# Hybrid decoder step: earlier key and query roots, down products with one wait per input tile, first two normed heads ahead of a low split

## The edit

On ScalarE, the root of a key or query sum is taken after the split of a weight slab and ahead of the wait for the next product. On TensorE, a wait for the copy of w1 tile 8 is added at the place where the end of the key and query sums is waited for. In the down products, the wait for all 11 hidden tiles becomes one wait ahead of each tile's block in the first of the eight products, and the wait for the modulation (second half only) moves to the second product. On VectorE, the norms of the first two GLA heads come ahead of the low split of a branch slab. The rows and sizes of all operations are as before.

```diff
--- before.py
+++ after.py
@@ -1364,6 +1364,8 @@
                         pe.wait_ge(sem("mod_made"), 2 * l + 2)
                         pe.wait_ge(sem("qk_made"), upto("qk_made", l, 5))
                         products_read(pe, "qk", l)
+                        p, u = psj(jobs["w1", l], OPEN - 1)
+                        pe.wait_ge(acc_free[p], u + 1)
                         values_turned()
                         new_decay()
                     if 12 <= k < 20:
@@ -1487,12 +1489,13 @@
                         blocks([(sl, b, Hh[:, b, :], Hl[:, b, :], p, b == 0, b == KT - 1,
                                  before if b == 0 else None, acc_full[p]) for b in range(KT)])
                         next_modulation(EARLY + e * EXP_SLABS + k)
-                    pe.wait_ge(sem("hid_made"), upto("hid_made", l, (e + 1) * FE))
-                    if e:
-                        pe.wait_ge(sem("mod_made"), 4)
                     for m in range(KT):
                         p = free_pair(j0, e * 30 + 2 * FE + m)
+                        if e and m == 1:
+                            pe.wait_ge(sem("mod_made"), 4)
                         for k in range(FE):
+                            if m == 0:
+                                pe.wait_ge(sem("hid_made"), upto("hid_made", l, e * FE + k + 1))
                             bi = m * FE + k
                             if bi % KT == 0:
                                 sl, before = slab_ready(s0, 2 * FE + bi // KT, e * FE)
@@ -1736,10 +1739,16 @@
                     link(act.activation(lt[:], la[:], ACT.Abs))
                     link(act.activation(lt[:], lt[:], ACT.Exp, scale=-1.0))
 
+                def root_taken(i):
+                    p = take(jobs["qk", l], i)
+                    act.activation(two(qrt[:, i, :]), pair(p), ACT.Sqrt, bias=eps[:], scale=1.0 / HD).then_inc(acc_free[p], 1)
+
                 def w1_tile(k):
                     if l == 0 and 0 < k <= 8 and k % 2 == 0:
                         first_row(1 + k // 2)
                     split_high(base["w1", l], k)
+                    if 4 <= k < OPEN:
+                        root_taken(k - 4)
                     if k == 11:
                         decay_exps()
                     if 13 <= k:
@@ -1807,9 +1816,6 @@
                         w1_tile(k)
                     else:
                         w3_tile(k - W1)
-                    if 4 <= k < OPEN:
-                        p = take(jobs["qk", l], k - 4)
-                        act.activation(two(qrt[:, k - 4, :]), pair(p), ACT.Sqrt, bias=eps[:], scale=1.0 / HD).then_inc(acc_free[p], 1)
                     if k == OPEN:
                         act.wait_ge(sem("vt_done"), upto("vt_done", l, 1))
                         act.activation(vtok[:].rearrange("p a b -> p (a b)"), ps[:, 6, :], ACT.Copy).then_inc(sem("vtok_made"), 1)
@@ -2564,10 +2570,10 @@
 
                 s0, j0 = base["br", l], jobs["br", l]
                 for mp in range(4):
-                    split_low(s0, mp)
                     if mp == 0:
                         group_normed(0)
                         group_normed(1)
+                    split_low(s0, mp)
                     if mp in (1, 2):
                         group_normed(mp + 1)
                         group_low(mp - 1)
```

## The program it belongs to

```python
def _rms(x, g):
    y = x32 * lax.rsqrt(jnp.mean(x32 * x32, axis=-1, keepdims=True) + EPS)
    return (y * g.astype(jnp.float32)).astype(x.dtype)

def _mixer(h, w_in, q_g, k_g, ...):
    z = h @ w_in
    ...
    q = _rms(qa.reshape(b, s, N_HEADS, HEAD_DIM), q_g)
    k = _rms(ka.reshape(b, s, N_KV, HEAD_DIM), k_g)
    ...
    g_out = _rms(g_out, gn_g).reshape(b, s, GV_W).astype(h.dtype) * jax.nn.silu(rb)
    merged = jax.nn.sigmoid(gate_a) * (a_out @ wpa) + jax.nn.sigmoid(gate_b) * (g_out @ wpb)
    return merged @ w_out, ...

def _swiglu(h, wg, wu, wd):
    return (jax.nn.silu(h @ wg) * (h @ wu)) @ wd
```

## Where the time went without the edit

| | before |
|---|---|
| time, median of 3 runs | 1831.71 us (1830.5 to 1836.29) |
| span of the profiled execution | 1831.2 us (its own time was not recorded apart from the three runs) |
| TensorE matmuls (PE) | 1757.4 us busy, 96%, 13625 instructions |
| VectorE (DVE) | 958.4 us busy, 52% |
| ScalarE (ACT) | 731.0 us busy, 40% |
| GpSimd (POOL) | 120.5 us busy, 7% |
| DMA | 196 GB/s over the span |
| mean granted TensorE clock | 0.977 |
| chain of work that ended last | PE 81%, DMA 6%, DVE 5%, issue 4%, ACT 3% |

### Its profile

One profiled execution on the slowest core, in us unless ns is written; L12 is line 12 of the kernel. 1 busy time (PEld: TensorE's weight loads), 2 busy tenths in 40 slices (PEclk: granted clock), 3 DMA queues, 4 the chain that ended last, 5 costly groups with the idle time before them and its releaser, 6 DMA issues.

```text
span 1831.2 us, 33829 instructions
## 1 busy us (share of the span) xinstructions
PE 1757.4 (96%) x13625; PEld 1576.1 (86%) x13625; DVE 958.4 (52%) x1526; ACT 731.0 (40%) x1157; POOL 120.5 (7%) x166
## 2 busy tenths in 40 slices
PE   6999999999999999999999999998799999999998
PEld 4888999998998999998988999997787986885976
DVE  4267461565332332333567461565677771663877
ACT  3346532533222122222446633431556651543564
POOL 1000010001010010000000010000200000000030
PEclk8999999999999999999999999998899999999999
DMA  9932242543867664222422232512967876969886
GB/s 375 386 109 85 87 143 94 203 156 113 301 217 248 235 217 147 93 82 81 158 77 83 84 141 98 201 70 82 358 232 295 289 253 261 359 225 390 313 301 245
DMA packets 96422, 361.24 MB, mean 197 GB/s; under 512 B 12212, under 2 KB 12244, under 8 KB 94480
## 3 DMA queue, kind: packets, MB, share of 16 engines
q1 hardware_dynamic: 65952, 241.07, 36.1%
q0 software_dynamic: 30320, 118.04, 17.8%
HBM read 309.75 MB, written 49.32 MB: 196 GB/s over the span
## 4 chain that ended last, share of the span: by engine, by line
PE 81%; DMA 6%; DVE 5%; issue 4%; ACT 3%; SPq 1%; DVEq 0%; POOL 0%; ACTq 0%
PE ps L734 48%; PE ps L1002 8%; PE ps L871 7%; PE ps L1001 3%; PE ps L1064 2%; DMA raw<-weights 2%; DMA g<-gates 2%; PE ps L906 2%; PE ps L950 1%; DMA first_ada<-weights 1%; SPq L521 1%; DMA more<-weights 1%; PE ps L1302 1%; ACT scb L1783 1%; PE ps L866 1%
## 5 line engine op out<-in xcount | busy, mean ns | idle before, releaser
L734 PE MATMUL ps<-Hh,wh 128*128 128x260 f32 x2080 | 604.4, 291 | 9.4 <-ACT qrt L1812 5.3
L734 PE MATMUL ps<-Hl,wh 128*128 128x260 f32 x2080 | 592.9, 285 | 0.0
L734 PE MATMUL ps<-Hh,wl 128*128 128x260 f32 x2080 | 591.8, 285 | 0.0
L734 PEld LDWEIGHTS ps<-Hh,wh 128*128 128x128 f32 x2080 | 396.9, 191 | 29.6 <-issue 28.8
L734 PEld LDWEIGHTS ps<-Hh,wl 128*128 128x128 f32 x2080 | 397.2, 191 | 0.0
L734 PEld LDWEIGHTS ps<-Hl,wh 128*128 128x128 f32 x2080 | 396.8, 191 | 0.2
L1965 DVE TENSOR_TENSOR wl<-raw,wh 128x1024 fp32r<-128x1024 f32 x168 | 205.4, 1223 | 338.4 <-ACT wh L1527 338.1
L1527 ACT ACTIVATE wh<-raw 128x1024 fp32r<-128x1024 f32 x168 | 177.1, 1054 | 217.8 <-PE ps L734 214.4
L1002 PE MATMUL ps<-XE,wh 128*128 128x512 f32 (+3 forms) x384 | 119.5, 378 | 6.7 <-DVE wl L2109 5.1
L734 PE MATMUL ps<-hidh,wh 128*128 128x260 f32 x352 | 101.4, 288 | 4.8 <-issue 3.2
L734 PE MATMUL ps<-hidl,wh 128*128 128x260 f32 x352 | 99.4, 282 | 0.0
(11 more groups left out here) (492 smaller groups left out, 2907.7 us busy)
## 6 DMA issues: line engine op xcount, KB each, us to landing
raw<-weights SPq DMA_DIRECT2D x243, 512.0 KB, 4.2
more<-weights SPq DMA_DIRECT2D x192, 512.0 KB, 6.9
ada<-weights POOLq DMA_DIRECT2D x16, 1536.0 KB, 8.0
slots<-nothing POOLq DMA_DIRECT2D x28, 704.0 KB, 12.8
first_ada<-weights POOLq DMA_DIRECT2D x8, 2048.0 KB, 13.4
gates<-stage POOLq DMA_DIRECT2D x32, 260.0 KB, 2.6
first_ada<-weights SPq DMA_DIRECT2D x16, 512.0 KB, 16.2
g<-gates POOLq DMA_DIRECT2D x2, 3120.0 KB, 12.3
```

The source lines that it names most:

```text
L734: mm = pe.matmul(out, w, v[:, cols], start=first and q == 0, stop=last and q == 2)
```

## On the chip

The edit saved 1.1% of the run time.

| | before | after |
|---|---|---|
| time, median | 1833.48 us (4 runs, 1830.5 to 1836.29) | 1813.66 us (4 runs, 1809.34 to 1814.46) |
| ratio | 1 | 0.989, 95% interval 0.9875 to 0.9906 |
| span of the profiled execution | 1831.2 us | 1812.1 us (its own time 1813.67 us) |
| TensorE matmuls | 1757.4 us busy, 96% | 1754.3 us busy, 97%, still 13625 instructions |
| VectorE, ScalarE busy | 958.4, 731.0 us | 958.5, 730.8 us |

A forecast was written before the change was run, and what follows sets the result against it. TensorE, busy 96% of the span, was taken to bound every touched stage. Idle time of 5.3 + 4.8 + 2.9 = 13.0 us plus 2 us overlap gave 15 us, less about one for DMA: 1817.5 us, range 1813 to 1823.

The forecast's parts named there:

- TensorE's own gaps: Stages the change touches: TensorE bounds each, so only idle time just before its products counts, 13.0 us in sum.
- the pipeline's overlap: At each of the ten gaps, the pipeline also loses its overlap: 0.2 us a gap, 2 us in all.
- The roots: After key or query sums: an earlier root frees the bank pair in time, removing 5.3 us, 4.3 in the second layer.
- The down products: First down block: ten blocks of six matmuls run during waits for the last hidden tile and modulation, removing 4.8 us.
- The head scales: Second pair's scales: wait for VectorE, behind a 1.2 us low split and its ScalarE wait, goes; 2.9 us, two layers.
- the term for each gap: At each of ten closed gaps: its idle time plus an estimated 0.2 us of lost pipeline overlap.
- a denser TensorE that is granted less: TensorE's clock: less granted, 0.4% more time would give 1839 us; chance of slower by over 0.3%, any cause, 0.02.
- The new wait: Delayed low split on VectorE: its slab is due about two slabs later, so it should cause no new wait.
- The deduction of about one microsecond: Later stages: waits for DMA may take back about one of the 15 us gained.

## Afterwards

### Why the prediction was right, and where its sum was short

The forecast was 1817.5 us, with 1813 to 1823; measured were 1813.66 us against 1833.48 before, ratio 0.989 (0.9875 to 0.9906). A gain of 14 us was forecast and 19.8 us came (19.1 between the two spans), so the time lies only 0.7 us inside the range: the range held, but the sum lacked a term, the clock behind the head scales.

**The main cause, TensorE's own gaps, was right.** It was argued that TensorE sets the pace wherever the change acts, so that each wait taken off it passes to the end. The change took no work away: VectorE and ScalarE stayed at 958 and 731 us busy. It closed ten gaps ahead of TensorE's products, which made those places 14.8 us shorter from instruction to instruction; the forecast had 13.0 us of idle time and 2 us for the pipeline's overlap. The 2 us came out (14.8 less 13.0 is 1.8), but with some luck: they were estimated from a first matmul's duration of 0.36 us against a steady distance of 0.13 us between starts, and the steady duration is 0.28 us.

**The roots** were put at 5.3 us of idle time, 6.5 with the overlap. They measured 1.17 us in the first layer and 5.54 us in the second, 6.7 us; with the roots alone the kernel took 1823.3 us against 1832.7, of which part was clock elsewhere.

**The down products** were put at 4.8 us, 5.2 with the overlap, since ten blocks of matmuls would cover the last hidden tile. They measured 1.69 and 3.41 us, 5.1 us; with them alone the kernel took 1825.7 us against 1832.7. The reading that the second half also waited for the modulation was right and could have been stronger: in a run of the changed kernel that put the modulation's wait back ahead of the first product of that half (and, in another stage, the old order of the head norms), while the hidden tiles were still waited for one by one, the 3.2 us were back in full.

**The head scales were mis-sized: 2.9 us of idle time forecast, 3.3 with the overlap; 5.8 us found.** The step that failed is the term for each gap, its idle time and 0.2 us of overlap, which takes what follows the gap to run as before. In each layer, TensorE's wait of 1.4 to 1.5 us for the two norms was followed, about one microsecond later, by 3.4 us at half clock, and the products there lost another 1.4 us. With the norms moved ahead and nothing else changed, the kernel took 1826.9 us against 1832.7 (ratio 0.9968, 0.9955 to 0.998), and the granted clock over the next 6 us rose from 0.72 to 1.00 in both layers. With one norm moved, which left steps of 0.33 and 0.68 us, the clock was full as well; with the old order put back in the changed kernel it was 0.72 again in both layers. The prediction looked at the clock only as a way to lose, by a denser TensorE that is granted less; it was the other way round.

**The new wait.** The late low split was said to cause none. It did not come late for its slab, but it holds back the freeing of a bank pair by up to 0.2 us.

**The deduction of about one microsecond** for later waits for DMA was not needed. Two later waits grew. In the experts, the wait for VectorE's hmm, the product of gate and up, went from 4.5 to 5.1 us. The wait for VectorE's tiles hT ahead of the experts went from 2.8 to 4.1 us, but it only took back what a shorter half clock just ahead of it had given: from 1202.8 to 1273.8 us of before, the difference did not move. The waits for weights did not grow.

**The sum.** 14.8 us of gaps and 2.8 us of clock behind the scales are 17.6 of the 19.1 us between the two spans. The remaining 1.5 us are the net of gains and losses at places that the change doesn't touch, and no run tried them one by one; most lie where stretches of half clock fall differently in each execution: with the down products alone, eight executions took 1822.0 to 1830.4 us, with mean clocks of 0.980 to 0.975. So the medians of single parts (9.4, 7.0 and 5.8 us, 22.2 in sum) say less of each part than its place in the paired traces (6.7, 5.1 and 6.1 us, 17.9 in sum).

### What to carry to other kernels

Where one engine is busy 96% of the span and its instructions keep their order, list the waits ahead of it and count each at its full length from start to start; ask of each whether something that does not need the result can be put in front of it, or whether the wait stands for more than the first use reads. Then look at the granted clock behind each gap: here a gap of 1.4 to 1.5 us that was followed by half clock was worth twice its length. Pair the instructions of the two traces before trusting a difference of medians that is no larger than the spread of the executions.

The Trainium skill, in "Perfetto Trace Analysis", Identifying the Most-Contended Engine, warns that the busy share of matmuls is not a good measure of how close a kernel is to its limit, because pipelined matmuls look smaller in the trace. This case shows the share misleading, but through the clock: in the second layer, TensorE was busy for all of the 6 us behind the scales both before and after, and held 36 matmuls before and 50 after. Of the 19.1 us between the spans, 16.0 us were idle time, and matmul busy time moved by the other 3.1 us, from 1757.4 to 1754.3.

### What the hardware showed that was not expected

The clock fell behind gaps far shorter than the longest ones that left it alone. A gap of 1.66 to 2.23 us (start to start) between products of the branch stage, with eight matmuls that read a single partition row behind it, was followed by 3.4 us at half clock in seven of eight places, 6.8 us in one of these. The gap of 3.4 us ahead of the second half's down products had no half clock behind it in the kernel before, with the roots alone and with the heads alone, but had it with one head ahead and with the modulation put back. At the length of the scales' gaps, neither a gap nor the eight one-row matmuls brought the half clock alone: the same eight matmuls with no gap or one of under 0.7 us ahead of them were followed by full clock in all 20 places of the traces, and so was the gap of 2.00 us ahead of the first half's down products, in all four traces that had it:

```profile
587.46 0.39 PE L734 MATMUL ps<-hidh,wh 128*128 128x260 f32 x1 [1.62 <-DVE hidl L2674]
```

What the two kinds of place differ in, beyond the one-row matmuls, was not tried, so why the scales' gap is the more harmful stays open; that closing it brings the full clock back is shown.
